# All mixers first, then the feed-forward parts on 1024 tokens at a time, with transposing loads, in an encoder layer on 8 cores

## The edit

All 20 mixers run first. For each block, the query projection of b+1 and the keys and values of b+2 come first, then gates and branch products, w_out, and the convolution inputs of b+2, with the attention of b+1 woven through these last stages. After w_out two things go to DRAM for each tile of 128 tokens: the float32 row (s_x1) and the normalised bf16 row (s_fx). Then come ten feed-forward steps of 1024 tokens. Each loads its two normalised blocks with transposing DMAs of 512x1024, so TensorE no longer transposes them, uses each weight column tile for both halves of 512 tokens, holds all 22 column tiles of the hidden row in SBUF, and forms each output half in one chain of 22 matmuls. From the seventeenth of these units on, eight PSUM banks are in turn instead of four. The second stage's buffers take the SBUF of the first stage's. In the mixer stage the product with the attention bias is written in place, in three buffers instead of two pairs. The weight casts of the feed-forward part are issued over a longer time.

```diff
-        self.cast_upto(NSLOT + 1 + (self.turns // 6 if self.turns < 48 else 2 + self.turns // 8))
+        n = self.turns
+        self.cast_upto(NSLOT + 1 + n // 6 if n < 48 else 14 + max(0, (n - 100) // 30))
...
+        z, wout = [("win", 3), ("win", 5)], [("wout", 0), ("wout", 1)]
+        if b == self.NB:
+            return out + wout
+        return out + (z + wout if b == self.NB - 1 else wout + z)
 
     def weights_in_order(self):
-        wseq = [("win", 1), ("win", 2), ("win", 0), ("win", 3), ("win", 5)] + [("win", 0)] + KVW + self.w_mixer(1)
-        for b in range(2, self.NB + 1):
-            wseq = wseq + self.w_mixer(b) + self.w_ffn()
...
     def weights_in_order(self):
-        wseq = [("win", 1), ("win", 2), ("win", 0), ("win", 3), ("win", 5)] + [("win", 0)] + KVW + self.w_mixer(1)
-        for b in range(2, self.NB + 1):
-            wseq = wseq + self.w_mixer(b) + self.w_ffn()
-        return wseq + self.w_ffn()
+        wseq = [("win", 1), ("win", 2), ("win", 0), ("win", 3), ("win", 5)]
+        for b in range(1, self.NB + 1):
+            wseq = wseq + self.w_front(b) + self.w_mixer(b)
+        for s in range(self.NB // 2):
+            wseq = wseq + self.w_ffn()
+        return wseq
 
...
     def turn(self):
+        k = self.next_bank
+        self.next_bank = (k + 1) % self.nbanks
+        self.nth.append(self.bump(("bank", k)) - 1)
+        self.bank_of.append(k)
         self.turns += 1
         return self.turns - 1
 
...
-            if n == 1 and b > 1:
-                self.norm_tile("f", b, i, 5 if b == 2 else 2)
+            if n == 1:
+                self.norm_tile("f", b, i, 2)
+                self.later(1, lambda: self.put("x1out", b, i))
+                self.later(3, lambda: self.put("fxout", b, i))
+                if b < self.NB:
+                    self.later(10, lambda: self.put("xw", b + 1, i))
         for i in range(4):
             for n in range(2):
                 units.append((8, lambda i=i, n=n: unit(i, n)))
         return units
 
-    def norm2_tr(self, b, i):
-        return (lambda: self.tr("f", b, i)), None
-
-    def ffn_units(self, b):
+    def ffn_units(self, s):
         ws, units = {}, []
 
-        def in_unit(ph, gi, jj, u):
-            if jj == 0 and u == 0:
-                ws["fi"] = self.wnext(("wfi", ph * NG0 + gi))
-            jl = gi * 2 + jj
+        def in_unit(g, jj, h, u):
+            if jj == 0 and h == 0 and u == 0:
+                ws["fi"] = self.wnext(("wfi", g))
+            j = g * 2 + jj
             if u == 0:
                 ws["s"] = self.silus
                 self.silus += 1
-            t = self.unit(ws["fi"], ("fi", b, ph, jl, u), ws["s"], self.count.get("mx", 0), self.last_cg, self.last_y)
+            t = self.unit(ws["fi"], ("fi", s, j, h, u), ws["s"], self.count.get("mx", 0), self.last_cg)
             if u == 1:
-                self.at["silu", ws["s"]] = self.last_up = t
-
-        def dn_unit(ph, n, s, i):
-            if i == 0:
-                ws["fd"] = self.wnext(("wfd", ph, n, s))
-                if s == 0:
-                    ws["bk"] = [self.turn() for _ in range(4)]
-            t = ws["bk"][i]
-            if s == 0:
-                if i == 3:
-                    self.group_done[ws["fd"]] = ("half", self.bump("half"))
-            else:
-                self.group_done[ws["fd"]] = ("bank", t)
-                self.at["dn", b, ph, n, i] = t
-            self.put("dn", b, ph, n, s, i, t, ws["fd"])
-            if s == 1 and ph == 1 and n == 1:
-                self.square("y", b, i)
+                self.at["silu", ws["s"]] = t
+
+        def dn_unit(n, r):
+            if r == 0:
+                for k in range(3):
+                    ws[k] = self.wnext(("wfd", n, k), keep=k)
+            t = self.turn()
+            self.at["dn", s, n, r] = t
+            last = r == 7
+            if last:
+                for k in range(2):
+                    self.group_done[ws[k]] = ("half", self.bump("half"))
+                self.group_done[ws[2]] = ("bank", t)
+            self.put("dn", s, n, r, t, ws[0], last)
+            if n == 1:
+                self.square("y", s, r)
 
                 def out():
-                    self.scale("y", b, i)
-                    self.put("store", b, i)
-                    if 1 < b < self.NB:
-                        self.load_xw(b + 1, i)
+                    self.scale("y", s, r)
+                    self.put("store", s, r)
                 self.later(2, out)
 
-        for ph in range(2):
-            for gi in range((NG0, NG1)[ph]):
-                for jj in range(2):
+        for g in range(NG):
+            for jj in range(2):
+                for h in range(2):
                     for u in range(2):
-                        units.append((8, lambda ph=ph, gi=gi, jj=jj, u=u: in_unit(ph, gi, jj, u)))
-            for n in range(2):
-                for s in range(2):
-                    for i in range(4):
-                        units.append((KC0[ph][s + 1] - KC0[ph][s], lambda ph=ph, n=n, s=s, i=i: dn_unit(ph, n, s, i)))
+                        units.append(lambda g=g, jj=jj, h=h, u=u: in_unit(g, jj, h, u))
+        for n in range(2):
+            for r in range(8):
+                units.append(lambda n=n, r=r: dn_unit(n, r))
         return units
 
 
...
-        self.weave(self.q_units(2), self.trs(3))
-        self.weave(self.kv_units((3,)), self.attn_chunks(2, (0, 1), behind=2), behind=2)
-        self.weave(self.z_units((3,)), self.attn_chunks(2, (2, 3), behind=2), behind=2)
-        self.weave(self.bg_units(1) + self.merge_units(1), [],
-                   extras=[(0.3, lambda: self.put("consts", ("gffn", "gfin")))] + self.slow_load(0.02, 4, 0) + self.slow_norm(0.5, 4, 0) + self.slow_load(0.72, 4, 1))
-        self.put("move")
-        self.guest = False
-        self.weave(self.wout_units(1), [],
-                   extras=self.conv_extras(2) + self.slow_norm(0.3, 4, 1) + [(0.3 + 0.23 * i, lambda i=i: self.put("spill", i)) for i in range(4)])
-        for b in range(2, NB + 1):
-            nt = b + 2
+        for b in range(1, NB + 1):
             if b < NB:
-                self.weave(self.bg_units(b) + self.merge_units(b), [], extras=() if b > 2 else (
-                    [(0.45 + 0.1 * i, lambda i=i: self.load_xw(2, i)) for i in range(4)] + self.slow_load(0.02, 4, 2) + self.slow_norm(0.5, 4, 2) + self.slow_load(0.72, 4, 3)))
-                self.weave(self.q_units(b + 1) + self.wout_units(b), self.trs(nt), lead=0.2 if b == 2 else 0.0,
-                           extras=self.slow_norm(0.0, 4, 3) if b == 2 else ())
-                self.weave(self.kv_units((nt,)) + self.z_units((nt,)), [self.norm2_tr(b, i) for i in range(4)],
-                           lead=0.35 if b == 2 else 0.25)
-                self.weave(self.ffn_units(b), self.attn_chunks(b + 1), extras=self.conv_extras(b + 1) + self.pre_extras(nt + 1))
-                self.casting = False
+                self.weave(self.q_units(b + 1) + self.kv_units((b + 2,)), self.trs(b + 2), until=0.33 if b < NB - 1 else 0.5,
+                           extras=self.conv_extras(b) if b > 1 else ())
+                units, extras = self.bg_units(b) + self.merge_units(b), self.pre_extras(b + 3)
+                if b == 1:
+                    extras = extras + [(0.2, lambda: self.put("consts", ("gffn",)))]
+                if b < NB - 1:
+                    units = units + self.wout_units(b) + self.z_units((b + 2,))
+                else:
+                    units = units + self.z_units((b + 2,)) + self.wout_units(b)
+                    extras = extras + self.conv_late(b + 1)
+                self.weave(units, self.attn_chunks(b + 1), extras=extras)
             else:
-                self.put("unspill")
-                self.weave(self.bg_units(b) + self.merge_units(b), [],
-                           extras=[(0.64 + 0.1 * i, lambda i=i: self.norm_tile("f", 1, i)) for i in range(4)])
-                self.weave(self.wout_units(b), [self.norm2_tr(1, i) for i in range(4)], until=0.5)
-                self.weave(self.ffn_units(1), [self.norm2_tr(b, i) for i in range(4)], lead=0.08, until=0.3)
-                self.weave(self.ffn_units(b), [])
+                self.weave(self.bg_units(b), [])
+                self.put("fxload", 0)
+                self.weave(self.merge_units(b), [])
+                self.put("gfin")
+                self.weave(self.wout_units(b), [])
+            self.casting = False
+        for s in range(NB // 2):
+            units = self.ffn_units(s)
+            for k, f in enumerate(units):
+                if s == 0 and k == 16:
+                    self.nbanks = 8
+                    self.put("wide")
+                f()
+                self.tick()
+                if k in range(12, 76, 8):
+                    self.put("x1load", s, (k - 12) // 8)
+                if k == 8 * NG - 1 and s + 1 < NB // 2:
+                    self.put("fxload", s + 1)
...
```

(202 more changed lines are left out.)

248 lines of the change are left out of this document (87 added, 161 removed).

## The program it belongs to

```python
def mixer(xn, w_in, b_gate, rpb, conv_w, w_attn_branch, w_conv_branch, w_out):
    proj = jnp.einsum('bld,de->ble', xn, w_in)             # w_in: 1024 x 5120
    q, k, v, u, bg, cg, gl = jnp.split(proj, splits, axis=-1)   # 6 x 512, gates 2 x 1024
    a = neighbourhood_attention(q, k, v, rpb)              # 8 heads of 64, window 8 rows x 16 columns
    c = bg * short_conv(cg * u, conv_w)
    gates = jax.nn.sigmoid(gl + b_gate)
    g_a, g_c = jnp.split(gates, 2, axis=-1)
    merged = g_a * jnp.einsum('ble,ed->bld', a, w_attn_branch) + g_c * jnp.einsum('ble,ed->bld', c, w_conv_branch)
    return jnp.einsum('bld,de->ble', merged, w_out)

def swiglu(xn, w_ffn_in, w_ffn_down):
    h = jnp.einsum('bld,df->blf', xn, w_ffn_in)            # 1024 -> 2 x 2816
    gate, up = jnp.split(h, 2, axis=-1)
    return jnp.einsum('blf,fd->bld', jax.nn.silu(gate) * up, w_ffn_down)

x = x + mixer(rms_norm(x, norm_mix_g), ...)
x = x + swiglu(rms_norm(x, norm_ffn_g), ...)
y = rms_norm(x, norm_final_g)
```

## Where the time went without the edit

| | |
|---|---|
| time, median of 3 runs (lowest to highest) | 4982.35 us (4734.15 to 5577.68) |
| profiled execution, its own time | 4733.34 us |
| span of its slowest core | 4731.8 us |
| TensorE matmuls busy | 4595.0 us, 97% |
| VectorE, ScalarE, GpSimd busy | 2259.7, 1373.5, 540.3 us (48%, 29%, 11%) |
| mean granted TensorE clock of the core | 0.994 |
| HBM read, written | 790.09 MB, 76.02 MB |
| chain that ended last | TensorE 93%, DMA 2%, issue 2% |

### Its profile

How to read it: one execution, slowest core, us unless ns; L and a number is a source line. 1 busy time by engine, 2 the same in 40 slices (tenths; PEclk the granted TensorE clock), 3 DMA queues, 4 the chain that set the end, 5 groups by cost and what they waited for, 6 DMA issues and landing times.

```text
span 4731.8 us, 73649 instructions; the slowest of 8 cores (4719.8 to 4731.8 us)
## 1 busy us (share of the span) xinstructions
PE 4595.0 (97%) x25786; PEld 2273.9 (48%) x26296; DVE 2259.7 (48%) x3602; ACT 1373.5 (29%) x2123; POOL 540.3 (11%) x888
## 2 busy tenths in 40 slices
PE   6889999999999999999999999999999999999998
PEld 3434454545454545454545454444444444545443
DVE  5434444545454545454545453545454444445543
ACT  5322223232222223232223232222323232222211
POOL 2000101010101010101010101111010101010200
PEclk9999999999999999999999999999999999999999
DMA  9999645454545454545454544545454545454543
GB/s 218 178 231 202 189 169 176 164 179 153 178 158 188 143 192 139 192 143 192 147 194 146 189 157 172 173 167 172 160 172 158 188 155 171 161 173 163 189 162 123
DMA packets 165461, 813.25 MB, mean 172 GB/s; under 512 B 15984, under 2 KB 47344, under 8 KB 100976
## 3 DMA queue, kind: packets, MB, share of 16 engines
q1 hardware_dynamic: 101952, 662.21, 41.3%
q0 software_dynamic: 63152, 146.29, 12.9%
HBM read 790.09 MB, written 76.02 MB: 183 GB/s over the span
## 4 chain that ended last, share of the span: by engine, by line
PE 93%; DMA 2%; issue 2%; DVE 1%; another core or an unknown queue 1%; ACT 1%; POOL 0%; SPq 0%; DVEq 0%; POOLq 0%; ACTq 0%
PE ps L892 70%; PE ps L993 16%; PE ps L1010 3%; PE ps L1025 2%; PE ps L928 2%; DMA sb_ring<-s_win 1%; DMA sb_ring<-s_wout 0%; DMA sb_mx<-x 0%; DMA y<-sb_xw 0%; ACT sb_pexp L1118 0%; DVE sb_er L1160 0%; DMA sb_xin<-x 0%; ACT sb_tmp L1058 0%; POOL sb_st L858 0%
## 5 line engine op out<-in xcount | busy, mean ns | idle before, releaser
L892 PE MATMUL ps<-sb_mx,sb_ring 128*128 128x512 bf16 x6489 | 1471.7, 379 | 10.5
L892 PE MATMUL ps<-sb_xnT,sb_ring 128*128 128x512 bf16 (+1 forms) x5963 | 1349.3, 378 | 28.4 <-DMA sb_ring<-s_win 14.3
L892 PEld LDWEIGHTS ps<-sb_mx,sb_ring 128*128 128x128 bf16 x6688 | 651.3, 98 | 722.7 <-issue 0.8
L892 PEld LDWEIGHTS ps<-sb_xnT,sb_ring 128*128 128x128 bf16 x6112 | 590.4, 98 | 721.2 <-issue 44.6
L993 PE MATMUL ps<-sb_ring,sb_hT 128*128 128x512 bf16 x3426 | 777.4, 380 | 4.9
L1111 ACT ACTIVATE sb_tmp<-ps 128x512 f32<-128x512 f32 x440 | 262.6, 597 | 947.8 <-PE ps L892 947.5
L993 PEld LDWEIGHTS ps<-sb_ring,sb_hT 128*128 128x128 bf16 x3520 | 340.9, 98 | 382.1 <-issue 2.2
L1254 DVE SCALAR_TENSOR_TENSOR sb_tmp<-sb_tmp,ps 128x512 f32<-128x512 f32 x440 | 302.6, 688 | 458.8 <-ACT sb_tmp L1111 458.1
L1229 DVE SCALAR_TENSOR_TENSOR sb_tmp<-sb_tmp,ps 128x512 f32<-128x512 f32 x320 | 219.7, 688 | 581.9 <-PE ps L892 573.4
L1101 ACT ACTIVATE sb_tmp<-ps,sb_bg 128x512 f32<-128x512 f32 x320 | 219.7, 687 | 677.8 <-PE ps L892 640.4
L854 POOL TENSOR_SCALAR sb_st<-sb_st 128x1 f32<-128x1 f32 x244 | 53.3, 219 | 3102.2 <-ACT sb_xntm L1058 2311.9
(11 more groups left out here) (113 smaller groups left out, 3086.8 us busy)
## 6 DMA issues: line engine op xcount, KB each, us to landing
sb_ring<-s_wfi SPq DMA_DIRECT2D x220, 1024.0 KB, 5.3
sb_ring<-s_win SPq DMA_DIRECT2D x195, 1024.0 KB, 7.0
sb_ring<-s_wfd SPq DMA_DIRECT2D x80, 768.0 KB, 4.2
sb_ring<-s_wfd SPq DMA_DIRECT2D x80, 640.0 KB, 3.9
sb_ring<-s_wbr SPq DMA_DIRECT2D x40, 1024.0 KB, 5.8
sb_ring<-s_wout SPq DMA_DIRECT2D x40, 1024.0 KB, 10.2
y<-sb_xw POOLq DMA_DIRECT2D x76, 512.0 KB, 5.8
sb_xw<-x POOLq DMA_DIRECT2D x72, 512.0 KB, 8.8
```

Of the source, the lines that this page charges most:

```text
L892: ins = handle.matmul(out_ap, l, m, start=(start and k == 0), stop=(stop and k == n - 1), skip_group_check=not (start and stop))
```

## Expected

The prediction took TensorE to bound the kernel, busy 4595 of 4731.8 us. It summed 4732 - 35 (transposes) - 20 (weight waits) + 77 (gap before w_out) = 4754, so about 4750 us, within 2%, range 4660 to 4860.

## Timing with the edit

Change in run time: +4.4%.

| | before | changed |
|---|---|---|
| time, median of all runs | 4738.86 us (10 runs) | 4944.03 us (9 runs) |
| ratio of the times, changed to before | | 1.0439, 95% interval 1.0426 to 1.0452 |
| span of the profiled execution | 4731.8 us | 4965.1 us |
| TensorE busy | 4595.0 us | 4692.1 us |
| TensorE idle (span less busy) | 136.8 us | 273.0 us |

The change makes the kernel 4.4% slower. Some executions of either kernel run with one die at a lower clock (hence the 4982.35 us shown for the kernel before, from three runs); every ratio and comparison here leaves them out.

The account below looks back on a forecast made before the run.

Parts of the forecast that it names:

- The attention chunks "may cost a few microseconds more": Mixer stage: attention chunks, woven among gates with four banks, may cost a few microseconds more; not in the sum.
- w_out directly behind the gates: 4.5 us a block, 77 us: In 17 middle blocks w_out, without the query projection before it, waits for GpSimd's last sum: 4.5 us each, 77 us added.
- A lower clock, priced at the gap ahead of w_out alone: After w_out's wait of 2.17 us, 8 matmuls and 8 transposes run slower: 1.9 us more, granted clock 0.83.
- The second norm's transposes leave TensorE: 35 us: TensorE loses 80 tiles of 8 transposing matmuls for the second norm, 0.44 us a tile, 35 us saved.
- Casts over a longer time: 20 us: Feed-forward weight casts spread over longer time give back most of the 12.0 and 10.6 us weight waits: 20 us saved.
- The rival: transposing loads as the danger: If load pairs took 95 us, TensorE waits 19 us at nine boundaries, about 4920 us; slower by over 2% had 0.28.

## Afterwards

### Why the prediction was wrong

The prediction was 4750 us, within 2% of the kernel before, with a range up to 4860; the kernel took 4944 us, 4.4% more.

The step that failed is the one on the attention: the prediction left what the closer weaving of the attention costs out of its sum, as "a few microseconds", and putting that distance back alone gave 93 us.

The main cause of the outcome is the order of work in the mixer stage, where attention, gates, norms and w_out now stand close together without the feed-forward matmuls between them. TensorE waited some 100 us for VectorE's product of the attention chunks (85 short waits; 6 us before), and 65 us for GpSimd's last sum ahead of w_out (18 waits; 2 us before), and after the longer of these waits ran at 1.2 GHz for microseconds. With three changes of order alone, and all the work kept (PV two chunks behind the scores, convolution inputs ahead of w_out, the second norm's scaling three units later), the time was 0.9964 of the kernel before. So the ratio went from 1.0439 to 0.9964, and all of the loss was in the order.

Point by point:

- *The attention chunks "may cost a few microseconds more".* This step failed. It was a remark without a row behind it, and they cost most. Before, a chunk's PV matmuls came 16 to 24 feed-forward matmuls (3.5 to 5.2 us) behind the scores, with hardly a wait. After, 57 of 314 chunks had only 8 matmuls (1.7 us) between, and these made 59 of some 90 us of waits between 450 and 2400 us. Most others had 16 matmuls and waited 27 us in all. In one such wait of 2.5 us, exp stood behind a norm's square on ScalarE and the product behind a scaling that itself waited for GpSimd. Setting PV two chunks behind, and nothing else, took 93 us away. Averages did not warn of this: VectorE was busy about half the time in the mixer stage.
- *w_out directly behind the gates: 4.5 us a block, 77 us.* The mechanism was right. It was priced at 4.5 us; put alone into the kernel before, in 17 blocks, the order cost 60 us, 3.5 us each. In the changed kernel GpSimd's sum came later, and the waits were 3.6 us on average. Putting the convolution inputs into the gap there gave 68 us, net of new waits and with fewer waits for the product.
- *A lower clock, priced at the gap ahead of w_out alone.* Too narrow. Most waits of 2 us or more in the mixer stage had slow matmuls behind them (one of 2.15 us had none), those for the product too: on core 0 TensorE was busy 4665 us against 4619, with 640 matmuls fewer. The mean clock from 450 to 2400 us was 0.97. With the convolution inputs in the gap it was 0.98, with PV two chunks behind 0.98, with both 0.99, and TensorE was then busy 4595 us. So the clock followed the waits and was not a cause of its own. The Trainium skill, "TensorE: Matmul & The Clock Gate", Part 1, has a clock that goes between 1.2 and 2.4 GHz by recent activity, and 426.7 and 215.7 ns from start to start for matmuls of 512 columns. The traces agree, with 0.41 and 0.216 us.
- *The second norm's transposes leave TensorE: 35 us.* They left (1312 matmuls of that kind before, 672 after). The prediction read TensorE as busy for 4595 us; cores with every record show 4619, which changes no term of the sum. With all three changes of order the kernel is 17 us faster than before, not the 55 us that this and the spread casts had promised; TensorE still waited 72 us for exp, against 11.5 us before, nearly all of it ahead of 1250 us.
- *Casts over a longer time: 20 us.* The waits for weights of 12.0 and 10.6 us left the early part, but one came in the last mixer block, where the weights stand in the queue behind the first two transposing loads. It was between 1.9 and 22.4 us on the eight cores, and 22.4 us on the slowest.
- *The rival: transposing loads as the danger, with a time near 4920 us.* The measured 4944 us is near that number, but not for that reason. They took 6.8 us from issue to landing in the median of 20, between the medians of 5.9 and 7.1 us of plain 1 MB weight loads, and TensorE was busy for all of the 2200 us that hold the nine boundaries between feed-forward steps. Only the first pair was slow, at most 39.0 us to landing. The Trainium skill, "Advanced Engine Details and Errata", X-Bar Transpose (TRN2), has transposing loads as fast as plain ones; the median here agrees, and the first pair does not.

### What to carry to other kernels

Where one engine is the bound and runs without a gap, look at what the dense stage does for the stages around it: here the feed-forward matmuls hid chains of ScalarE, VectorE and GpSimd, and a stage order that moves them away must bring distance back by other means. Count, in matmuls, how far a consumer stands behind its producer, and look at what stands ahead of the producer in each in-order queue, above all an instruction that itself waits for a third engine. Price a wait of TensorE above its length, since the matmuls behind it run slower, and read that from the rows behind a wait that is already there.

### What the runs showed of the hardware

- A wait of 2.5 us on TensorE cost 3.5 us on average in the otherwise nearly gapless kernel (60 us for 17 added waits). Behind waits of 2.5 to 2.7 us, the next 8 or 16 matmuls took 3.3 and 5.1 us instead of 1.7 and 3.5.
- A wait taken away at one place gave only part of its price, as the next one in line came forward (68 us of an expected 95; 93 of 165), and the two together gave 160 us of an expected 265. Only with the third change, in VectorE's queue, was the whole loss back.
- With 8 matmuls (1.7 us) between scores and PV 49 of 57 chunks waited, with 16 (3.5 us) 26 of 210. Exp took 1.0 to 1.3 us and the product 0.7 us.
- Transposing loads of 512x1024 bf16 from DRAM landed in 6.8 us in the median, and the first pair, issued beside the mixer's other traffic, took up to 39 us.
